# Adding three weighted attention groups in PSUM instead of on VectorE

## The edit

The two additions on VectorE are left out. TensorE turns each of the three weighted groups to channels with a matmul against the identity, and the three are accumulated in one place of PSUM: twelve matmuls a tile where there were four transposes.

```diff
                 def combined(dve, tt):
                     dve.wait_ge(S(f"cm_in{tt % 4}"), 32 * (tt // 4 + 1))
                     num = ga[:, tt % 4, :, :].rearrange("p g (h c) -> p g h c", c=HD)
-                    link[0](dve.tensor_tensor(num, num, wg[:, tt, :, :].unsqueeze(3).to_broadcast([P, 3, HEADS, HD]),
-                                              ALU.mult))
-                    o = ga[:, tt % 4, 0, :]
-                    link[0](dve.tensor_tensor(o, o, ga[:, tt % 4, 1, :], ALU.add))
-                    dve.tensor_tensor(o, o, ga[:, tt % 4, 2, :], ALU.add).then_inc(S("cm_o"), 1)
+                    dve.tensor_tensor(num, num, wg[:, tt, :, :].unsqueeze(3).to_broadcast([P, 3, HEADS, HD]),
+                                      ALU.mult).then_inc(S("cm_o"), 1)
...
                     for c in range(4):
-                        tr = pe.transpose(ps[:, 6 + tt % 2, c * P:(c + 1) * P], ga[:, tt % 4, 0, c * P:(c + 1) * P], ident[:, :])
-                    tr.then_inc(S("cm_tr"), 1)
+                        for g in range(3):
+                            mm = pe.matmul(ps[:, 6 + tt % 2, c * P:(c + 1) * P], ga[:, tt % 4, g, c * P:(c + 1) * P],
+                                           ident[:, :], start=(g == 0), stop=(g == 2))
+                    mm.then_inc(S("cm_tr"), 1)
```

## The computation

```python
m_all = jnp.max(jnp.stack(maxes), axis=0)
wts = [jnp.exp(mx - m_all) for mx in maxes]
num_tot = sum(w[..., None] * n for w, n in zip(wts, nums))
den_tot = sum(w * d for w, d in zip(wts, dens))
o_attn = (num_tot / den_tot[..., None]).reshape(B, S, ATTN_WIDTH).astype(x.dtype)
z_attn = proj[..., OFF_ATTN_GATE:OFF_RWKV]
y_attn = (o_attn * jax.nn.silu(z_attn)) @ w_up_attn[l]
...
merged = jax.nn.sigmoid(g_attn) * y_attn + jax.nn.sigmoid(g_rwkv) * y_rwkv
```

## The kernel as it stood

| | us |
|---|---|
| median of 3 runs | 2817.01 (2813.15 to 2817.75) |
| the profiled execution's own time | 2816.3 |
| its span in the profile | 2814.2 |
| PE busy, share of the span | 2623.2, 93% |
| DVE busy | 1457.9, 52% |
| ACT busy | 1061.0, 38% |
| POOL busy | 341.7, 12% |
| combining the tiles in VectorE, first start to last start | 1289.2 to 1332.6 |
| last matmul of the stage starts | 1385.95 |

### Profiler output for the unedited kernel

One profiled execution on the slowest core, in us unless ns is written; L12 is line 12 of the kernel. 1 busy time (PEld: TensorE's weight loads), 2 busy tenths in 40 slices (PEclk: granted clock), 3 DMA queues, 4 the chain that ended last, 5 costly groups with the idle time before them and its releaser, 6 DMA issues. The chain is left out here.

```text
span 2814.2 us, 43703 instructions
## 1 busy us (share of the span) xinstructions
PE 2623.2 (93%) x18018; PEld 2128.2 (76%) x18018; DVE 1457.9 (52%) x2199; ACT 1061.0 (38%) x1879; POOL 341.7 (12%) x365
## 2 busy tenths in 40 slices
PE   7999999999999999988798999998999899869997
PEld 5777777776777887877586778767888777758886
DVE  5225553544644233146734341056666664689997
ACT  4214412111145134142346212135666421247775
POOL 0003410001100000011200000014111001102111
PEclk9999999999999999999899999999999999979999
DMA  7563662224203113027432223110000145379997
GB/s 220 187 226 112 180 190 76 80 78 125 98 28 109 31 36 102 14 71 229 128 115 85 53 71 111 46 66 1 2 1 1 55 156 143 143 289 364 384 377 247
DMA packets 261441, 353.93 MB, mean 126 GB/s; under 512 B 62363, under 2 KB 172595, under 8 KB 259836
## 3 DMA queue, kind: packets, MB, share of 16 engines
q1 hardware_dynamic: 212556, 199.96, 22.2%
q0 software_dynamic: 33456, 126.00, 13.7%
q10 hardware_dynamic: 15232, 25.17, 2.5%
HBM read 281.09 MB, written 74.70 MB: 126 GB/s over the span
## 5 line engine op out<-in xcount | busy, mean ns | idle before, releaser
L235 PE MATMUL ps<-h_hi,st_w_lo 128*128 128x512 f32 x848 | 351.5, 415 | 18.3 <-PEq L826 6.8
L236 PE MATMUL ps<-h_lo,st_w_hi 128*128 128x512 f32 x848 | 334.4, 394 | 0.0
L237 PE MATMUL ps<-h_hi,st_w_hi 128*128 128x512 f32 x848 | 334.3, 394 | 0.0
L232 DVE TENSOR_TENSOR ew_lo<-wraw,ew_hi 128x1024 fp32r<-128x1024 f32 x192 | 223.7, 1219 | 9.6 <-ACT ew_hi L229 6.5
L235 PEld LDWEIGHTS ps<-h_hi,st_w_lo 128*128 128x128 f32 x848 | 161.6, 191 | 67.7 <-issue 36.0
L229 ACT ACTIVATE ew_hi<-wraw 128x1024 fp32r<-128x1024 f32 x192 | 189.5, 1056 | 12.9 <-DMA wraw<-w_e_gate 6.6
L237 PEld LDWEIGHTS ps<-h_hi,st_w_hi 128*128 128x128 f32 x848 | 161.4, 190 | 35.0
L236 PEld LDWEIGHTS ps<-h_lo,st_w_hi 128*128 128x128 f32 x848 | 161.8, 191 | 31.4 <-issue 2.4
L232 DVE TENSOR_TENSOR st_w_lo<-wraw,st_w_hi 128x1024 fp32r<-128x1024 f32 x60 | 85.9, 1432 | 188.2 <-ACT st_w_hi L229 187.6
L235 PE MATMUL ps<-h_hi,w_ring_lo 128*128 128x512 f32 (+1 forms) x336 | 134.8, 401 | 2.5 <-DVE h_lo L232 1.5
L236 PE MATMUL ps<-h_lo,w_ring_hi 128*128 128x512 f32 (+1 forms) x336 | 133.6, 398 | 0.0
(11 more groups left out here) (611 smaller groups left out, 6194.6 us busy)
## 6 DMA issues: line engine op xcount, KB each, us to landing
wraw<-w_in SPq DMA_DIRECT2D x98, 512.0 KB, 4.9
wraw<-w_e_gate SPq DMA_DIRECT2D x64, 512.0 KB, 11.9
wraw<-w_e_up SPq DMA_DIRECT2D x64, 512.0 KB, 13.0
wraw<-w_e_down SPq DMA_DIRECT2D x64, 512.0 KB, 14.2
mod_w<-w_mod POOLq DMA_DIRECT2D x12, 2048.0 KB, 9.7
gates<-st_zo ACTq DMA_DIRECT2D x40, 256.0 KB, 2.2
rw_in<-rw_scan POOLq DMA_DIRECT2D x8, 1280.0 KB, 6.0
wraw<-w_out SPq DMA_DIRECT2D x16, 512.0 KB, 5.9
```

Of the source, the lines that this page charges most:

```text
L232: return dve.tensor_tensor(dst, src, hi.bitcast(F32), ALU.subtract)
L235: pe.matmul(out, a[1], b[0], start=first, stop=False)
L236: pe.matmul(out, a[0], b[1], start=False, stop=False)
L237: return pe.matmul(out, a[0], b[0], start=False, stop=last)
```

## Measured

Run time stayed within half a per cent, up by 0.29%.

| | before | after |
|---|---|---|
| median of 7 runs, us | 2816.61 (2813.15 to 2819.58) | 2825.39 (2819.83 to 2828.91) |
| ratio to before | | 1.0029, 95% interval 1.0018 to 1.0041 |
| the profiled execution's own time, its span | 2816.3, 2814.2 | 2823.1, 2821.0 |
| joining stage, start of its first to start of its last matmul | 111.9 (1274.07 to 1385.95) | 117.2 (1279.82 to 1397.04) |
| span from there to the end | 1428.3 | 1424.0 |

A forecast was written before the change was run, and what follows sets the result against it. VectorE, helped by transfers, was taken to set the pace. Its chain gives 4 to 5 us and less slow clock about 1; 5 us was taken, 2817 - 5 = 2812 us, range 2806 to 2817.5.

The forecast's parts named there:

- additions of 11.6 us: On VectorE, two additions a tile with gaps, about 1.45 us, eight times, are removed; much of it is not on the path.
- the last low half: Last low half of the attention output, which TensorE awaits 7.0 us before its last twelve groups; forecast 4 to 5 us earlier.
- about 1 us from the clock: Gain in the joining stage from less slow clock on TensorE, beside the 4 to 5 us from VectorE's chain.
- the seventh tile's product: VectorE's product for the seventh tile, which waits for its load; forecast about 3 us earlier.
- the price of the added work on TensorE: Eight more 128-column products a tile on TensorE, about 0.12 us each, 1 us a tile, 8 us in all.
- The bound "at most 9": Most the stage could gain: 12 us of pauses and some 5 us of slow clock, less 8 us of added work.
- the sum of 5 us: Gain taken for the kernel: 4 to 5 us from VectorE's chain and about 1 us from less slow clock.
- 12 us of pauses and 5 us of slow clock: TensorE's waits and its slow running in the joining stage, the most that the forecast counted as recoverable.
- The strongest way to the other side: Transfers still set when the last tiles arrive, TensorE's 8 us come in full, only 5 us of pauses go: 2820 us.
- The chance of 0.05 for a slower kernel: Chance given to a slower kernel, against 0.42 for faster by over 0.2% and 0.53 for within 0.2%.
- the first wait for low halves: TensorE's 2.1 us wait; six tiles of added work lie ahead and fill it, so TensorE arrives there later than VectorE.

## Review

### Why the prediction was wrong

The main cause: turning and adding the three groups costs TensorE 2.60 us a tile, not the 1.35 us or so that was reckoned, since each plain float32 matmul runs as two records (entries of the trace) of 0.108 us, and a transpose as one. That is 18 us more TensorE time over eight tiles. Shorter pauses and less slow clock (projection matmuls further apart than the 0.227 us of full speed) gave back some 12 to 13 us of it, and the stage came out 5.3 us longer. With twelve transposes a tile in place of the twelve matmuls, one record each and each overwriting the last, and everything else as in the change, the kernel took 2811.77 us; with matmuls it takes 2825.39. Accumulating is not what costs: four plain matmuls that accumulate nothing, in place of the four transposes of the kernel before, left two records each as well and took 0.81 us a tile where the transposes took 0.35. With the additions kept on VectorE beside the twelve matmuls the kernel took 2826.62 us: against the matmuls' price their removal bought little.

Point by point:

- That additions of 11.6 us leave VectorE, and that only a part lies on the path, was right. With them left out and four transposes kept, the stage became 5.6 us shorter and the kernel took 2811.32 us, 0.9985 of before (0.9972 to 0.9997). The prediction had reckoned that the last low half comes 4 to 5 us earlier, and about 1 us from the clock; in that kernel the low half came 5.0 us earlier, counted from the start of the stage. One link was smaller: the seventh tile's product came 2.0 us earlier, not 3.
- The step that failed is the price of the added work on TensorE: "Sixteen plain float32 ones took 2.05 us, so about 0.12 us each, 1 us a tile, 8 us in all". The 16 were records, and eight matmuls. The trace of before already showed it: the line of the Fourier step from which the price was taken has 64 records, and its loops issue 32 matmuls. The added work was also counted as eight more instructions, but the four transposes that were there became matmuls too, so that 4 records became 24, not 12. Measured: 2.25 us a tile, 18 us in all.
- The bound "at most 9" and the sum of 5 us rested on these 8 us. With 7 us added in truth, by twelve transposes a tile, the time was 2811.77 us where 2812 was forecast, 2 to 7 us under before by its interval, and the stage was 5.1 us shorter. That supports the rest of the sum; that the two times agree so closely is partly luck, as the interval is wider than that. With 18 us, the prediction's own terms (12 us of pauses and 5 us of slow clock) could not have paid even if all had gone; 3.8 us of waits for low halves, 1.0 us of the wait for the first combined tile and 4.2 us of slow clock stayed.
- The strongest way to the other side, 2820 us, had transfers still hold the last tiles, TensorE's added time come in full and only 5 us of pauses go. It had the side right and TensorE as the limit, and its added time came from the same wrong price. The rest did not happen: of the added 18 us some 12 to 13 were given back, and the stage grew by 5.3. The chance of 0.05 for a slower kernel rested on that price too.
- That TensorE would arrive later than VectorE at the first wait for low halves fits: that wait, 2.1 us before, is gone. It is no proof, as with the additions left out and no work added to TensorE it was gone as well.

The Trainium skill, "TensorE: Matmul & The Clock Gate", Part 4: PE-mode transpose, describes the transpose as a mode of its own and gives about 275 ns for one of 128x128 in bf16 in a kernel. The traces agree on the duration for float32 too, a median of 272 ns, but plain float32 has 275 ns a record: the duration of a record does not tell the two apart, the number of records does. The Trainium skill, "TensorE: Matmul & The Clock Gate", Terms, says that the transpose mode is four times faster for FP32. Here it is about twice: 0.103 us for a transpose (1.23 us a tile / 12) against 0.217 us for a matmul (2.60 us / 12); the measurement decides.

What stays open: the medians differ by 8.8 us and the stage of the two profiles by 5.3. The interval of the ratio, 1.0018 to 1.0041, is 5 to 12 us, so the stage can be the whole of it. In the profiles, the code ahead of the stage took 5.8 us longer and the code behind it 4.3 us less; over six kernels the stage starts at 1274 to 1280 us and the rest takes 1424 to 1434, though nothing differs there but what went before. A profile of one execution does not resolve 3 us outside the stage. The time of four plain matmuls in place of four transposes, 1.0015 of before (1.0004 to 1.0026), has the sign of the added work, but the stage of its one profile was 2.2 us shorter, in good part because a load that no edit touched took 5.2 us in place of 6.7; so that profile does not show where the time went.

### What to carry to other kernels

Price moved work by what its own kind costs on the engine that takes it, and count records against the instructions in the loops before dividing: a float32 transpose and a plain float32 matmul with the identity have the same shape and the same duration in a row, and the second cost about twice as much here. Pauses take up added work only as far as they reach: here 7 us of it (twelve transposes a tile) made the stage 0.5 us longer, and 18 us (twelve matmuls) 10.9 us longer, each beside the kernel with four transposes and no additions. So where a sum is moved into PSUM, price the whole of the new turning (2.25 us more a tile here), set the pauses of the engine that takes it against that, and count of the saved additions (1.45 us a tile) only what lies on the path: about 5.6 of 11.6 us here.

### What the runs showed of the hardware

- A plain float32 matmul of 128 columns leaves two weight loads (192 ns each) and two matmul records; a transpose leaves one of each, and its weight load is shorter (140 ns). Two records take 0.217 us from start to start, nearly as long as a float32r matmul of 512 columns takes here (0.227 us).
- Added work on TensorE paid for part of itself through the clock: from before to the change, the granted clock of the stage rose from 0.91 to 0.97. Behind the long pause the clock was still low: the projection matmuls there took 0.63 us in place of 0.39. Before, behind 7.0 us of standing still, the granted clock was 0.50 from 1350.4 to 1354.5 us, the lower of its two levels (1.2 GHz), and 1.00 (2.4 GHz) from 1375 to 1385 us.
- The same 24 records took 2.70 us behind a pause of 1.0 us, at a granted clock of 1.00, and 4.16 us behind a pause of 2.4 us, where it was 0.63 (the change, and the change with the additions kept).

The timeline of TensorE after, behind its longest pause of the stage:

```profile
1363.15 0.80 PE L235 MATMUL ps<-oa_hi,mg_w_lo 128*128 128x512 f32 x1 [3.84 <-DVE oa_lo L232]
1363.74 0.63 PE L236 MATMUL ps<-oa_lo,mg_w_hi 128*128 128x512 f32 x1
```
